# c's product per tile of h in four column tiles, FFN1's first two chunks passed over each tile as it is made, and the first mean on TensorE

**Profile.** One profiled execution on the slowest core, in us unless ns is written; L12 is line 12 of the kernel. 1 busy time (PEld: TensorE's weight loads), 2 busy tenths in 40 slices (PEclk: granted clock), 3 DMA queues, 4 the chain that ended last, 5 costly groups with the idle time before them and its releaser, 6 DMA issues.

```text
span 678.5 us, 8217 instructions; the slowest of 8 cores (674.9 to 678.5 us)
## 1 busy us (share of the span) xinstructions
PE 639.8 (94%) x3092; PEld 485.1 (72%) x3092; DVE 540.5 (80%) x796; ACT 256.9 (38%) x318; POOL 197.0 (29%) x278
## 2 busy tenths in 40 slices
PE   4799999999999899999999899999997897999995
PEld 0138888888887688888888689887885885666663
DVE  0358989999689899999997766567699677999983
ACT  1346234313212213131321445672221525777762
POOL 0000003999999999980000000250000000000000
PEclk9899999999999999999999999999999798999998
DMA  8995575769466665573845123322544839999940
GB/s 251 335 321 196 186 253 182 205 230 263 172 206 207 221 229 219 227 263 125 303 167 188 56 82 105 124 67 97 176 191 144 290 131 315 323 341 342 341 162 20
DMA packets 20631, 140.04 MB, mean 206 GB/s; under 512 B 2544, under 2 KB 2800, under 8 KB 5488
## 3 DMA queue, kind: packets, MB, share of 16 engines
q1 hardware_dynamic: 20592, 139.52, 61.2%
HBM read 138.61 MB, written 0.90 MB: 206 GB/s over the span
## 4 chain that ended last, share of the span: by engine, by line
PE 75%; DVE 12%; DMA 6%; issue 3%; ACT 2%; SPq 1%; DVEq 0%; ACTq 0%
PE acc L1371 26%; PE acc L1376 13%; PE acc L1735 7%; PE acc L1529 5%; DVE pn L787 4%; DMA late<-in_ada_pe 4%; PE acc L1738 3%; DMA raw<-in_down 3%; PE pn L1735 3%; PE acc L1409 2%; PE pn L1529 2%; PE acc L1684 2%; PE acc L1474 2%; DVE wlo L984 1%; PE acc L1391 1%
## 5 line engine op out<-in xcount | busy, mean ns | idle before, releaser
L787 DVE SCALAR_TENSOR_TENSOR pn<-ada,c_row 128x1024 f32<-128x1024 f32 x144 | 182.8, 1269 | 3.8 <-DMA ada<-in_ada 0.6
L1371 PE MATMUL acc<-hl,whi 128*128 128x512 f32 x672 | 164.3, 396 | 0.0
L1371 PEld LDWEIGHTS acc<-hl,whi 128*128 128x128 f32 x672 | 126.6, 188 | 30.9
L507 ACT ACTIVATE whi<-raw 128x2048 fp32r<-128x2048 f32 (+2 forms) x46 | 77.3, 1683 | 56.8 <-DMA raw<-in_down 40.2
L984 DVE TENSOR_TENSOR wlo<-raw,whi 128x2048 fp32r<-128x2048 f32 (+2 forms) x41 | 83.6, 2039 | 13.0 <-ACT whi L507 10.6
L1376 PE MATMUL acc<-hl,wlo 128*128 128x512 f32 x336 | 85.5, 396 | 0.0
L1371 PE MATMUL acc<-hid,whi 128*128 128x512 f32 x308 | 74.6, 397 | 2.1 <-ACT whi L507 2.1
L1376 PEld LDWEIGHTS acc<-hl,wlo 128*128 128x128 f32 x336 | 63.3, 188 | 15.4
L507 ACT ACTIVATE hid<-h 128x512 fp32r<-128x512 f32 x22 | 13.9, 632 | 154.1 <-DVE h L1008 154.1
L1371 PEld LDWEIGHTS acc<-hid,whi 128*128 128x128 f32 x308 | 57.9, 188 | 16.8 <-ACT whi L507 2.9
L488 POOL TENSOR_TENSOR hl<-h,hl 128x256 fp32r<-128x256 f32 (+1 forms) x16 | 12.6, 789 | 136.2 <-ACT hl L507 135.9
(11 more groups left out here) (365 smaller groups left out, 1084.2 us busy)
## 6 DMA issues: line engine op xcount, KB each, us to landing
ada<-in_ada SPq DMA_DIRECT2D x36, 1024.0 KB, 6.3
raw<-in_up SPq DMA_DIRECT2D x29, 1024.0 KB, 7.6
raw<-in_down SPq DMA_DIRECT2D x16, 704.0 KB, 6.8
raw<-in_proj SPq DMA_DIRECT2D x8, 1024.0 KB, 5.0
late<-in_up SPq DMA_DIRECT2D x8, 1024.0 KB, 11.3
ada_pe<-in_ada_pe SPq DMA_DIRECT2D x4, 1024.0 KB, 11.9
late<-in_ada_pe SPq DMA_DIRECT2D x4, 1024.0 KB, 27.3
more<-in_up SPq DMA_DIRECT2D x4, 1024.0 KB, 9.3
```

Source lines behind the costliest of these rows:

```text
L507: return fn(out, in_, ACT.Copy, scale=scale)
L787: ins = stt(out=junk, in0=ada[i % 2][:, k], scalar=1.0, in1=c_row[:, c], op0=ALU.mult, op1=ALU.mult, accum_out=mod[:, ADA_DVE[2 * i + k], ...
L1371: mm(bank(n), w_of(whi[c % HI], t), rhs[:, t, part], start=(t == 0 and part == 0), stop=False)
```

**Starting point.**

| what | value |
|---|---|
| time, median of 3 runs | 712.03 us (708.52 to 734.18) |
| span of the profiled execution, slowest core | 678.5 us |
| TensorE busy (matmul) | 639.8 us, 94% |
| VectorE busy | 540.5 us, 80% |
| ScalarE busy | 256.9 us, 38% |
| DMA | 140.04 MB, mean 206 GB/s |
| VectorE's products, L787 | 144 at 1269 ns, 182.8 us |
| VectorE's splits of weights, L984 | 41 at 2039 ns, 83.6 us |
| chain of waits: L1371 and L1376 on TensorE | 26% and 13% of the span |

**Task.**

```python
def decoder_layer(x, c, pos, h0_re, h0_im, s0, lw):
    ...
    mod = jax.nn.silu(c) @ w_ada + b_ada
    sh1, sc1, g1, sh2, sc2, g2, sh3, sc3, g3 = jnp.split(mod[:, None, :], N_MOD, axis=-1)
    h = modulate(rmsnorm(x, norm_ffn1), sh1, sc1)
    x = x + 0.5 * g1 * swiglu(h, ffn1_w_in, ffn1_w_out)
    h = modulate(rmsnorm(x, norm_mix), sh2, sc2)
    ...
```

**Patch.** c's product for shift and scale of FFN1 is arranged by tile of h: each of 8 weight tiles (1 MB) holds the 128 shift and the 128 scale columns of one tile. Its eight matmuls of 256 columns write into the four groups of 32 output partitions in turn (k modulo 4), with silu(c) padded to 32 columns; two transposes turn the rows, and VectorE sums the four parts. The loads come in the order parameters, x in two halves, weight tile 0, chunk 0, weight tile 1, chunk 1, the other six weight tiles, chunk 2, `c_row`. The mean of the squares is eight accumulating matmuls with a matrix of 1/1024, so that it stands in every partition; root and reciprocal are taken of 128x512. h is made tile by tile (norm and gain, then scale and shift, own columns with their own scalars), and the hi passes of chunks 0 and 1 and the lo pass of chunk 0 follow each tile. The lo pass of chunk 1 comes last. Chunk 1 is split ahead of the loop, and chunk 2's hi part ahead of `c_row`'s silu.

```diff
-ADA_PE = list(range(SC1, SC1 + DT)) + list(range(SH1, SH1 + DT))
-ADA_BLOCKS = len(ADA_PE) // 4
+ADA_PE = range(SH1, SC1 + DT)
...
+        nt, mod_rows = h32, [t[:, 0:2 * P] for t in tmp]
...
+        mod_out, mod_turned = [b[:, 0:2 * P] for b in (own_a, own_b)], [b[:, 0:2 * P] for b in (pn1, pn0)]
...
-            for i in range(4):
+            for s in range(2):
+                t = slice(DT // 2 * s, DT // 2 * (s + 1))
+                sp.dma_start(x[:, t], a["x"].rearrange("p (t n) -> p t n", t=DT)[:, t]).then_inc(x_in[s], 16)
+            load_ada_pe(0)
+            load_chunk(0)
+            load_ada_pe(1)
+            load_chunk(1)
+            for i in range(2, DT):
                 load_ada_pe(i)
-            sp.dma_start(x[:], a["x"].rearrange("p (t n) -> p t n", t=DT)).then_inc(x_in, 16)
-            sp.dma_start(x_g[:], a["x_g"].rearrange("p (t n) -> p t n", t=DT)).then_inc(x_in, 16)
-            for i in range(4, 2 * ADA_BLOCKS):
-                load_ada_pe(i)
-            load_chunk(0)
-            load_chunk(1)
+            load_chunk(2)
             sp.dma_start(c_row[:], a["c"].rearrange("p (c k) -> p c k", c=NC_)).then_inc(c_in, 16)
...
+                if j == 0:
+                    act.wait_ge(x_in[m // (DT // 2)], 16)
+                    fn(sq[m % 2][:], x[:, m], ACT.Square).then_inc(sq_ready, 1)
+                    return
...
             act.wait_ge(prm_in, 16)
-            cs = prmv("c")
-            fn(cs, cs, ACT.Silu).then_inc(cs_ready, 1)
+            act.wait_ge(eps_ready, 1)
+            fn(c_pad[:, :, 0:NC_], prmv("c").rearrange("p (k c) -> p k c", c=NC_), ACT.Silu).then_inc(cs_ready, 1)
             fn(s5t[:, 0], lam[:, 2], ACT.Exp).then_inc(s5_exp, 1)
-            act.wait_ge(x_in, 32)
+            fn(rms[:, 0:1], eps_t[:], ACT.Sqrt)
             for m in range(DT):
                 square(0, m)
-            act.wait_ge(eps_ready, 1)
-            norm_root(1, slice(0, 4))
-
-            def read_mod_rows(i):
-                act.wait_ge(mod_rows_done, i + 1)
-                copy(mod_rows[:, 512 * i:512 * (i + 1)], acc[i // 2][0:NC_, i % 2]).then_inc(mod_rows_act, 1)
+            act.wait_ge(sq_used, DT)
+            fn(pn0, pn0, ACT.Sqrt, bias=eps_t[:]).then_inc(root_ready, 1)
+
+            def read_mod_rows(t):
+
+                act.wait_ge(mod_rows_done, t + 1)
+                if t >= 2:
+                    act.wait_ge(mod_turn_done, t - 1)
+                copy(mod_rows[t % 2], mod_out[t % 2]).then_inc(mod_rows_read, 1)
+            read_mod_rows(0)
+            split_hi(0)
+            hi_tile(0)
+            read_mod_rows(1)
+            hi_tile(1)
+            split_hi(1)
             read_mod_rows(2)
-            split_hi(0)
             read_mod_rows(3)
-            act.wait_ge(shift_ready, 1)
-            hi_tile(0)
-            hi_group(0)
-            for t in range(1, DT):
+            for t in range(2, DT - 2):
                 hi_tile(t)
-            split_hi(1)
+                read_mod_rows(t + 2)
+            hi_tile(DT - 2)
+            hi_tile(DT - 1)
+            split_hi(2)
             act.wait_ge(c_in, 16)
             fn(c_row[:], c_row[:], ACT.Silu).then_inc(c_ready, 1)
...
-                    if not (j == 0 and f == 0):
+                    if j or f >= 2:
...
-            def scale_tile(t):
-                stt(out=halves(nt[:, t]), in0=halves(x[:, t]), scalar=mod[:, SC1 + t, 0:1], in1=pn[:, :, 0:HALF],
-                    op0=ALU.mult, op1=ALU.mult).then_inc(nt_ready, 1)
+            def norm_tile(t):
+                st.mark(stt(out=xr[:, t], in0=x[:, t], scalar=prmv("gain")[:, t:t + 1], in1=rstd[:], op0=ALU.mult, op1=ALU.mult))
+
+            def modulate_tile(t):
+
+                dve.wait_ge(mod_turn_done, t + 1)
+                quarters = mod_turned[t % 2].rearrange("p (w q c) -> p w c q", w=2, q=4)[:, :, 0:NC_]
+                v.tensor_reduce(mod_sum[:], quarters, AX.X, ALU.add).then_inc(mod_turn_read, 1)
+                dve.wait_ge(mod_turn_read, t + 1)
+                sh, sc = mod[:, SH1 + t], mod[:, SC1 + t]
+                st.mark(v.tensor_scalar(sh, mod_sum[:, 0], prmv("bias")[:, SH1 + t:SH1 + t + 1], None, ALU.add))
+                st.step(v.tensor_scalar(sc, mod_sum[:, 1], prmv("bias")[:, SC1 + t:SC1 + t + 1], 1.0, ALU.add, ALU.add))
+                st.mark(v.tensor_scalar(nt[t % 2][:, 0:GB], xr[:, t, 0:GB], sc[:, 1:2], sh[:, 1:2], ALU.mult, ALU.add))
+                v.tensor_scalar(nt[t % 2][:, GB:TOK], xr[:, t, GB:TOK], sc[:, 0:1], sh[:, 0:1], ALU.mult, ALU.add).then_inc(nt_ready, 1)
 
             def lo_tile(t):
                 dve.wait_ge(h_hi_ready, t + 1)
-                stt(out=hl[:, t, 1, GB:TOK], in0=nt[:, t, GB:TOK], scalar=mod[:, SH1 + t, 0:1], in1=hl[:, t, 0, GB:TOK].bitcast(F32),
-                    op0=ALU.add, op1=ALU.subtract).then_inc(h_lo_ready, 1)
+                dve.wait_ge(nt_ready, t + 1)
+                st.wait()
+                tt(hl[:, t, 1], nt[t % 2][:], hl[:, t, 0].bitcast(F32), ALU.subtract).then_inc(h_lo_ready, 1)
...
-            for m in range(DT):
-                sum_squares(0, m)
...
+            dve.wait_ge(x_in[0], 16)
+            dve.wait_ge(x_in[1], 16)
+            st.mark(v.tensor_copy(x_g[:], x[:, :, 0:GB]))
+            dve.wait_ge(root_ready, 1)
+            st.step(v.reciprocal(rstd[:], pn0))
...
+            for t in range(4):
+                norm_tile(t)
+                if t < 2:
+                    modulate_tile(t)
+                    lo_tile(t)
+                if t == 0:
+                    split_lo(0)
+            for t in range(2, DT):
+                modulate_tile(t)
+                if t < DT - 2:
+                    norm_tile(t + 2)
+                lo_tile(t)
+                if t == 5:
+                    split_lo(1)
...
-                    split_lo(UP[j] + f + 1)
+                    if j or f != 1:
+                        split_lo(UP[j] + max(f, 1) + 1 if j == 0 else UP[j] + f + 1)
...
+            pe.wait_ge(prm_in, 16)
+            for m in range(DT):
+                pe.wait_ge(sq_ready, m + 1)
+                ins = mm(pn0, prmv("mean"), sq[m % 2][:], start=(m == 0), stop=(m == DT - 1))
+                ins.then_inc(sq_used, 1)
+            pe.wait_ge(cs_ready, 1)
+
+            def mod_tile(t):
+
+                pe.wait_ge(ada_pe_in[t], 16)
+                if t >= 2:
+                    pe.wait_ge(mod_rows_read, t - 1)
+                for k in range(DT):
+                    q = k % 4
+                    ins = mm(mod_out[t % 2][32 * q:32 * q + 32], c_pad[:, k], ada_pe[t][:, k], start=(k < 4), stop=(k >= 4))
+                ins.then_inc(mod_rows_done, 1)
+
+            def turn_mod(t):
+                pe.wait_ge(mod_rows_read, t + 1)
+                if t >= 2:
+                    pe.wait_ge(mod_turn_read, t - 1)
+                for w in range(2):
+                    cols = slice(P * w, P * (w + 1))
+                    ins = nc.tensor.transpose(mod_turned[t % 2][:, cols], mod_rows[t % 2][:, cols], ident)
+                ins.then_inc(mod_turn_done, 1)
+
+            def early_hi(c, t):
+
+                if t == 0:
+                    pe.wait_ge(hi_ready, c + 1)
+                for part, tiles in enumerate((h_hi_ready, h_lo_ready)):
+                    pe.wait_ge(tiles, t + 1)
+                    for s in range(2):
+                        mm(bank(2 * c + s), up_w(s)(whi[c], t), hl[:, t, part], start=(t == 0 and part == 0), stop=False)
+
+            def early_lo(c, s, t):
+                if t == 0 and s == 0:
+                    pe.wait_ge(lo_ready, c + 1)
+                ins = mm(bank(2 * c + s), up_w(s)(low(c), t), hl[:, t, 0], start=False, stop=(t == DT - 1))
+                if t == DT - 1:
+                    ins.then_inc(acc_ready, 1)
+
+            def early_lo_pair(t):
+                for s in range(2):
+                    early_lo(0, s, t)
+
+            mod_tile(0)
+            turn_mod(0)
+            early_hi(0, 0)
+            mod_tile(1)
+            early_lo_pair(0)
+            turn_mod(1)
+            early_hi(0, 1)
+            early_hi(1, 0)
+            early_hi(1, 1)
+            mod_tile(2)
+            early_lo_pair(1)
+            turn_mod(2)
+            mod_tile(3)
+            turn_mod(3)
+            for t in range(2, DT - 1):
+                early_hi(0, t)
+                early_hi(1, t)
+                if t < DT - 2:
+                    mod_tile(t + 2)
+                early_lo_pair(t)
+                if t < DT - 2:
+                    turn_mod(t + 2)
+            early_hi(0, DT - 1)
+            early_lo_pair(DT - 1)
+            early_hi(1, DT - 1)
+            for s in range(2):
                 for t in range(DT):
-                    for part, (tiles, group) in enumerate(((h_hi_ready, hs_hi_ready), (h_lo_ready, hs_lo_ready))):
-                        pe.wait_ge(tiles, t + 1)
-                        if t == 0:
-                            pe.wait_ge(group, 1)
```

(108 more changed lines are left out.)

16 lines of the change are left out of this document (4 added, 12 removed).

**Predicted.** FFN1's preparation alone runs first, then TensorE is never idle and VectorE nearly full. Of 16 us gained, chunk 3's 6 us delay leaves about 9, thin slack takes 1: 712 less 8 is 704 us, range 695 to 713.

**Effect.** Change in run time: +0.7%.

The changed kernel takes 716.32 us (median of 7, 714.21 to 717.88) and the kernel before 712.39 (median of 7, 708.52 to 734.18). The ratio is 1.007, with a 95% interval of 1.0049 to 1.009: a little slower, where a gain was forecast, and outside the forecast range.

What follows compares the result with a forecast made beforehand.

Steps and rivals of the forecast that it cites:

- 712 less 8: Whole kernel: the time before, 712 us, less a net gain of 8 us, giving the forecast of 704 us.
- about 9: FFN1: the gain in us said to stay from 16 us after chunk 3's lo part comes some 6 us late.
- the last term, Another 1 us for VectorE's thin slack later: Later in the kernel: VectorE's thin slack, with ada loads ahead of weights in one queue, takes another 1 us.
- c's product in column tiles, about 1 us a tile in place of 3.4: FFN1's preparation on TensorE: eight 256-column matmuls per tile of h, four column tiles at once, about 1 us instead of 3.4.
- The way to the other side: c's product: column tiles run one after the other, 3.4 us a tile, VectorE's products slip 10 us, ending at 722 us.
- Reciprocal of 4.2 us: FFN1's preparation on VectorE: a 512-column reciprocal added, 4.2 us, as 6.4 times the 0.66 us of 80 columns.
- Chunks 0 and 1 done near 57 us, 16 us earlier: FFN1's start on TensorE: the last lo pass of chunk 1 ends near 57 us, 16 us earlier than before.
- VectorE's 2.8 us a tile: Making h before FFN1: VectorE needs some 2.8 us per tile for norm, sum, modulations and lo.
- VectorE's products no earlier than 60.18 us: FFN1: c's row waits on ScalarE behind the last h tile, so VectorE's products start no earlier than 60.18 us.
- Chunk 3 some 6 us late: FFN1: VectorE needs about 10.8 us per chunk against TensorE's 11.25, so chunk 3 finds its lo part some 6 us late.

Runs made afterwards that it cites:

- its second trace: Trace from running the kernel before again, unchanged, to see its clock: 721.32 us, beside 721.44 for the kernel before; the profiled execution took 692.65 us.

**Why the prediction was wrong.**

**The main cause.** TensorE comes to a stop of 5.6 to 6.6 us ahead of FFN1's chunk 3, at the same place on all eight cores, and gains only 2.2 us ahead of it where 16 were forecast. The stop costs its length, and the clock behind it costs more where the kernel before would have kept its own. On one chip the changed kernel took 726.9 us where the kernel before took 692.4. There the matmuls behind the stop run at a granted clock of 0.50, the lower of the two levels (1.2 GHz), for some 4 us, and then, after some 5 us at 1.00, at 0.81 until about 259 us on every core, while TensorE is never idle. A pass of 16 matmuls takes 4.37 us at 0.81 and 3.91 at 1.00.

This was shown from both sides. With ten more products on VectorE ahead of FFN1, the kernel before got a stop of 7.8 us, 0.81 on all cores behind it, and took 730.5 us in place of 692.4. On another chip the changed kernel with silu of c's row moved earlier still had a stop of 3.4 us, 0.81 on all cores behind it, and took 724.9 us; with none of VectorE's products beside chunk 0 as well, the stop was gone, all cores kept 1.00 from 60 to 310 us, and it took 695.7 us, against 721.6 for the kernel before. (The unaltered changed kernel was not run on that chip.) Of 248 core executions of kernels whose traces show all cores stopping early in FFN1 for 3.4 us or more, none had a mean clock above 0.934; of 264 of the kernel before, 132 had.

In the comparison that was forecast the clock is only a part of it. 2.2 us gained and 6.05 lost are 3.9 lost, and the medians differ by 3.9 us (716.3 against 712.4). That agreement may be chance, as the clocks of the kernel before in those executions are not on record. In the trace of the changed kernel from that comparison six of eight cores went to 0.81 at 72 to 74 us, some 8 us ahead of the stop, and no run shows why; behind the stop the clock of all eight changed between 0.81 and 1.00 again and again until about 410 us, where on the two chips of the other runs it stayed at 0.81 for about 160 us.

**The base: "712 less 8".** The rows came from an execution with a mean clock of 0.978 and a span of 678.5 us, and the 712 us from others. On another chip, executions of the kernel before that took 708 us and more all had cores at a mean clock of 0.90 or less; that the timed ones here had such clocks too is worked out from that. So the change was priced at a clock that the timed runs most likely did not have. This also fits that the first comparison shows 0.7% only: there the kernel before took 708.5 to 734.2 us itself. On the chip where its three fastest executions took 682 to 684 us, the same change costs 6.4%. The sum had a slip as well: 16 us gained and 6 us lost leave 10, where "about 9" was written, and 9 with the last term, not 8.

**c's product in column tiles, about 1 us a tile in place of 3.4: right.** It took 1.07 us. The Trainium skill, page "TensorE: Matmul & The Clock Gate", section "Why this matters for your kernels", has matmuls with few output rows run concurrently when each writes its own group of 32 partitions, 2.38 times faster for three; here the estimate of 3.4 us one after the other against the measured 1.07 is 3.2 times for four; no run made them one after the other. The way to the other side that was named, tiles one after the other, did not happen, although the time did end on the other side.

**Reciprocal of 4.2 us: somewhat too long.** It took 3.36 us for 512 columns.

**Chunks 0 and 1 done near 57 us, 16 us earlier: this step failed, and it is the largest miss of the sum.** They end at 70.8 us, 2.2 us earlier. With 2.2 in place of 16 and the rest as it was, the forecast would have been some 718 us. VectorE's 2.8 us a tile was taken as the pace, but TensorE's queue sets it: per tile 1.07 us of product, 0.44 of turning, 0.73 and 2.40 of passes make 4.64, and the tiles follow each other every 4.4 us. Before that, TensorE waited 5.0 us for the first tile with the second tile's product queued behind that wait, and ran at a clock of 0.50 to 0.7 for much of 24 to 40 us. With the products of tiles 1 and 2 put ahead in its order, the third chunk began at 63.1 us.

**VectorE's products no earlier than 60.18 us: right in kind, far off in size.** The silu of c's row was seen to wait behind the last tile. The last tile's hi part was copied at 63.7 us, some 12 us later than thought; chunk 2's hi part and the silu came behind it, and the products started at 73.86 us, 13.7 later than before.

**Chunk 3 some 6 us late: right in size (6.05 us), wrong in price.** The late part is the hi part and not the lo part that was named: ScalarE makes it behind its copy of chunk 1's result, and waits 6.71 us for VectorE to get through its products to that result. And it was booked as 6 us alone. What it costs besides can be read from cores of one chip. Cores of the changed kernel with a mean clock of 0.929 took 697.7 us, cores of the kernel before over 0.965 took 676.5: 21 us for the stop and what follows it. This fits the rows: 6.6 us of stop, and 535 matmuls in place of 589 in 140 us, an estimate of 15 us over the 160 us of the low stretch. Cores of the changed kernel at 0.866, which in the trace have a second low stretch from about 416 us, took 724.3, another 27 us. That the cores at 0.929 had only the first stretch is taken from the kernel before with ten more products, whose traced cores at that clock had it so.

**Another 1 us for VectorE's thin slack later: not shown by itself.** In 237 to 300 us VectorE was busy for 56.52 of 63 us, less than before, as TensorE held it up.

**What stays open.** The kernel before falls to 0.87 on some cores too, without such an early stop, much more often on one chip than on another; no trace of such a core was taken. Why six cores had 0.81 ahead of the stop in the first comparison is open too. Nor is it shown why a stop takes all cores down, some or none. An early stop of 3.4 us or more at the same place on all cores was followed by the low level on every core in four kernels. A stop of 2.1 us of all cores near 380 to 405 us was followed by it on none (first trace of the kernel before), four (its second trace) and all eight (the changed kernel on the second chip). With five products fewer beside chunk 0, six cores stopped for 3.4 to 4.1 us near 381 to 388 us, and two of them fell. With chunks split ahead, six cores had stops of up to 5.8 us scattered over some 10 us, and none of them had such a low stretch. So length alone does not settle it. That cores must restart together for it is a guess that fits most of these, and no run tests it.

**What to carry to other kernels.**

When work is moved ahead of a dense TensorE stage, look for the first place where another engine that started later has to hand TensorE something, and give that engine the lead back in the same change (here by taking five of 144 products away from the first chunk and moving one silu). A stop of a few us that all cores share can cost more than its length through the clock behind it, some 21 us with the stop here where the kernel before kept its clock. Before a profile's span is set against a median, compare their granted clocks: the slowest of the cores is what is timed.

**What the runs showed of the hardware.**

- The granted clock has a level of 0.81 between 0.50 and 1.00. On two chips it set in some us after TensorE had stopped and come back, and lasted about 160 us (99 to 259 us and 416 to 576 in the changed kernel, 82 to 243 in the kernel before with ten more products, 393 to 552 in the kernel before), then left with TensorE busy. In the first comparison it came and went again and again up to about 410 us, and on six cores first with no stop ahead of it. Neighbouring cores (0 and 1, 2 and 3, and so on) mostly had it together.
- The Trainium skill, page "TensorE: Matmul & The Clock Gate", section "Seeing it yourself", has a current limit take a whole die to 13/16 of its clock once a third core of it runs dense matmuls, and keep it there while the load lasts. The level agrees (13/16 is 0.8125). The rest does not here: with the stop taken away, all eight cores ran matmuls without a gap of over 0.7 us from 64 to 210 us at 1.00, the level came on two cores of a die alone, and where it came it ended under full load.
- At 0.81 the matmuls of 512 columns cost 12% more time and not 23% (4.37 against 3.91 us for 16). From 100 to 240 us a core did 535 of them against 589 at 1.00.
- Between kernels without an early stop the mean clock of a core tells nearly its whole time: near 0.976 some 677 us, near 0.947 some 689, near 0.873 some 718 for the kernel before, and 678.6 and 690.0 for the changed kernel without its stop at the first two levels. At equal clock the change, freed of its stop, is therefore worth about nothing; the 26 us by which its median was below that of the kernel before on one chip went with the clock (36 of 40 core executions over 0.935 against 24 of 64), and why it kept it more often is not shown. With stops the time is longer at the same clock: 697.3 us at 0.965 to 0.970 with chunks split ahead.
